# Values of a pair of heads computed with tokens on partitions, in a two-layer encoder kernel

## The chip, the cores and the metric

The kernel runs on one core of a Trainium2 chip. The metric is device time in microseconds (us), the median of several runs of the whole program. TensorE (PE in the profile; PEld is its weight load) multiplies, VectorE is DVE, ScalarE is ACT, GpSimd is POOL, and SyncE (SP) starts the transfers.

## What is computed

Two requests of 512 tokens and width 1024 pass through the same two layers: a dilated-window attention of 8 heads (stage A of the kernel), then latent attention of 16 heads (stage B), then a last norm. The change lies in the values of the second layer. Cut to what matters:

```python
kv = (rms_norm(c_kv, kv_norm_g) @ w_kv_up).reshape(B, S, B_HEADS, B_NOPE + B_V)  # 256 -> 16 * (64 + 64)
kf = concat([kv[..., :B_NOPE], k_rope])          # keys
v = kv[..., B_NOPE:]                             # values, 64 per head
s = einsum('bqhd,bkhd->bhqk', qb, kf) * scale
p = softmax(s, axis=-1)
o = einsum('bhqk,bkhd->bqhd', p, v)
```

Inputs and outputs are float32. The kernel holds each factor of a product as a rounded high part and the rest as a low part, and forms a product as three: high by high, high by low, low by high (`SPLIT_PRODUCT`).

## The kernel before, in words

A matmul here computes out = lhsT.T @ rhs: lhsT is loaded as weights (at most 128 by 128), the columns of rhs (at most 512) stream past, and the result lands in a PSUM bank of 128 partitions by 512 float32 columns.

Stage A takes the first three quarters of the span. Of it only two kinds of products matter below, since they have 128 streamed columns: L802 (24 in a row for each request and group) and L835 (between products of 256 columns of L833).

`stage_b_heads` works on the 16 heads in 8 pairs. A pair has four units, (head, request). All five engines walk one list of steps, `ORDER`, and each does its own part of each step in that order; nothing is reordered at run time. Pair 0 is written out, pairs 1 to 6 are a hardware loop, pair 7 is written out, and `LAST_STEPS` ends the work. Steps with a negative unit belong to the pair before, so two pairs overlap. The steps:

- `q_up`, `k_up`: queries and keys of the pair from the latents `cT`, dimensions on partitions, 512 tokens as columns (L1796, L1787).
- `v_up`: values of both heads and one request, 2 * 64 dimensions on partitions and 512 tokens as columns: 2 contraction tiles by 3 split products, so 6 products of 512 columns (L1804). ACT copies them to `vTb` in SBUF (L1622), which frees the PSUM bank.
- `v_turn`: four transposes of 128 by 128 (L1841) put tokens on partitions; ACT writes the high part of `v` (L1627), and DVE the low part, by subtracting it from the PSUM bank (L1719).
- `score` (L1820), `exp` (ACT L1636), `norm` (POOL L1542, the last of four on ACT L1643): softmax rows of 128 queries by 512 keys. DVE finds their maximum (L1726).
- `turn` (L1831): four transposes of the probabilities; ACT and DVE split them into `pTb` (L1647, L1737). `weigh` (L1854): probabilities by values, 2 products of 512 columns, with `v` as weights.
- `out` (L1866): a row tile of the output projection of the pair before, added to X by DVE (L1750).

Five PSUM banks form a ring that `k_up`, `q_up`, `v_up`, `score` and `out` use in turn (`ring`): a step waits until the bank's previous user has been taken (`ring_taken`). Two further banks are for transposes (`turning`), and the last collects `weigh`.

Of the kernel before, what the change touches and what calls it, by code (L numbers as in the profile page):

```python
# [12 lines left out]
ALU = mybir.AluOpType  # L13
ACT = mybir.ActivationFunctionType
AX = mybir.AxisListType

P = 128
D = 1024
KT = D // P
S = 512  # L20
NB = 2
QT = S // P
# [11 lines left out]
SPLIT_PRODUCT = ((HI, HI), (HI, LO), (LO, HI))  # L34
# [870 lines left out]
B_NOPE, B_ROPE, B_V = 64, 32, 64  # L905
# [9 lines left out]
def stage_b_in(nc, io, X, after, ident, minus_half, keep):  # L915
# [412 lines left out]
    ("weigh", -1, 0), ("score", 0, 1), ("turn", -1, 2), ("score", 0, 2), ("exp", 0, 0), ("v_turn", 0),  # L1328
# [4 lines left out]
    ("v_turn", 1), ("weigh", 0, 0), ("score", 1, 3), ("y", -1), ("turn", 0, 2), ("exp", 1, 2), ("weigh", 0, 1),  # L1333
# [36 lines left out]
TURNERS = ("turn", "v_turn")  # L1370
# [23 lines left out]
def stage_b_heads(nc, io, X, ident, minus_half, keep):  # L1394

    cT, kT, gateT = keep["cT"], keep["kT"], keep["gateT"]
    with ExitStack() as ctx:
        def sb(name, shape, dt=F32):
            return ctx.enter_context(nc.sbuf_tensor(name, shape, dt))

        def sem(name):
            return ctx.enter_context(nc.semaphore(name))
# [3 lines left out]
        vT = sb("vTb", [P, NB, S])  # L1406
# [29 lines left out]
        k_hi, q_hi = sem("k_hi"), sem("q_hi")  # L1436
# [140 lines left out]
        def _(act):  # L1577
# [8 lines left out]
            def body(p, steps):  # L1586
                for s in steps:
# [30 lines left out]
                    elif s[0] == "v_up":  # L1618
# [3 lines left out]
                        act.activation(vT[:, b, :], ps[:, :], ACT.Copy).then_inc(ring_taken[slot], 1)  # L1622
                    elif s[0] == "v_turn":
                        b = s[1]
                        n, bank, _ = turning(p, s)
                        act.wait_ge(turned, n + 1)
                        act.activation(v[:, b, :, :, 0:B_V].rearrange("p t h c -> p (t h) c"),  # L1627
                                       turn_ps[bank][:].rearrange("p (a c) -> p a c", c=B_V),
                                       ACT.Copy).then_inc(turn_hi, 1)
# [54 lines left out]
        def _(dve):  # L1684
# [4 lines left out]
            def body(p, steps):  # L1689
                for s in steps:  # L1690
# [24 lines left out]
                    elif s[0] == "v_turn":  # L1715
                        b = s[1]
                        n, bank, _ = turning(p, s)
                        dve.wait_ge(turn_hi, n + 1)
                        dve.tensor_tensor(v[:, b, :, :, B_V:2 * B_V].rearrange("p t h c -> p (t h) c"),  # L1719
                                          turn_ps[bank][:].rearrange("p (a c) -> p a c", c=B_V),  # L1720
                                          v[:, b, :, :, 0:B_V].rearrange("p t h c -> p (t h) c"),
                                          ALU.subtract).then_inc(turn_taken, 1)
# [45 lines left out]
        def _(pe):  # L1768
            def free_turning(p, s):
                n, _, used = turning(p, s)  # L1770
                if not (isinstance(p, int) and p == 0 and used == 0):
                    pe.wait_ge(turn_taken, n - 1)

            def body(p, steps):
                first = isinstance(p, int) and p == 0
                for s in steps:
# [23 lines left out]
                    elif s[0] == "v_up":  # L1800
                        b = s[1]
                        for k in range(KKV):
                            for m, (a, z) in enumerate(SPLIT_PRODUCT):
                                ins = pe.matmul(ps[:, :], wkv[a][:, k * 2 * P + P:(k + 1) * 2 * P],  # L1804
                                                cT[1][z][:, k, b * S:(b + 1) * S],
                                                start=(k == 0 and m == 0), stop=(k == KKV - 1 and m == 2))
# [27 lines left out]
                    elif s[0] == "v_turn":  # L1834
                        b = s[1]
                        free_turning(p, s)
                        _, slot, used = ring(p, ("v_up", b))
                        pe.wait_ge(ring_taken[slot], used + 1)
                        bank = turning(p, s)[1]
                        for t in range(QT):  # L1840
                            ins = pe.transpose(turn_ps[bank][:, t * P:(t + 1) * P], vT[:, b, t * P:(t + 1) * P],  # L1841
                                               ident[:, :])
                        ins.then_inc(turned, 1)
                    elif s[0] == "weigh":
                        u, kb = s[1:]
                        N = unit(p, u)
                        hd, b = UNITS[u % 4]

                        pe.wait_ge(turn_taken, turning(p, ("turn", u, kb))[0] + 1)
                        if kb == 0 and not (first and u == 0):  # L1850
                            pe.wait_ge(o_taken, N)
                        for part in (HI, LO):

                            ins = pe.matmul(o_ps[:, :], v[:, b, kb, hd, :], pT[part][:, kb % 2, :],  # L1854
                                            start=(kb == 0 and part == HI), stop=(kb == 3 and part == LO))
                        if kb == 3:
                            ins.then_inc(o_done, 1)
                    elif s[0] == "out":
                        half, i = divmod(s[1], NT)
                        b, j = divmod(i, QT)  # L1860
                        if s[1] in (0, QT):
                            pe.wait_ge(y_split, unit(p, 0) - 1 + s[1] // QT)
                        if i == 0:
                            pe.wait_ge(o_w_split, 2 * p - 1 + half)
                        for m, (a, z) in enumerate(SPLIT_PRODUCT):
                            ins = pe.matmul(ps[:, :], yT[a][:, b, j * P:(j + 1) * P],  # L1866
                                            wo[z][:, half * HALF:(half + 1) * HALF], start=(m == 0), stop=(m == 2))
                        ins.then_inc(ring_done, 1)
# [154 lines left out]
```

## Time and profile before

| what | number |
|---|---|
| median of 3 runs | 1799.57 us (1798.11 to 1801.09) |
| profiled execution, its own time | 1798.98 us |
| its span, first to last instruction | 1797.2 us |
| busy: PE, DVE, ACT, POOL | 96%, 61%, 40%, 23% |
| heads of the second layer, from about | 1352 us |
| a looped pair of heads | 51.23 us |
| busy in it: PE, DVE, ACT, POOL | 51.23, 45.98, 39.79, 38.86 us |

The busy times are of one profiled execution, so sums of durations are compared with its 1798.98 us. Matmuls are pipelined: the profile gives each a duration that overlaps the next, and what a matmul costs in a stream is read from the distance between two starts.

### The profile page before, as it was taken

How to read it: one execution, taken by the hardware profiler on the slowest of the kernel's cores; microseconds unless marked ns; L12 is line 12 of the kernel's file. 1: busy time of each engine (PE TensorE's matmuls, PEld its weight loads, DVE VectorE, ACT ScalarE, POOL GpSimd, SP SyncE). 2: the span in 40 equal slices, each digit the busy share in tenths (PEclk: the TensorE clock that was granted, in tenths of full speed). 3: DMA queues.
4: the chain of work that ended last, by engine and by line, in shares of the span. 5: the costliest groups of instructions: out<-in, count | busy, mean ns of one | idle time of the engine just before them, and what ended most of it. 6: DMA issues, size and time to landing. Idle time of an engine off the chain costs nothing. (4 is left out here: it accounts for less than half of the span.)

```text
span 1797.2 us, 24653 instructions
## 1 busy us (share of the span) xinstructions
PE 1722.1 (96%) x8720; PEld 1456.8 (81%) x8720; DVE 1104.8 (61%) x1966; ACT 724.7 (40%) x1465; POOL 409.2 (23%) x328
## 2 busy tenths in 40 slices
PE   6999999999999999999999999689997999999995
PEld 5888888888888888888888888579786888888883
DVE  5354355355456455455545546553887889898996
ACT  5323323323322322322222231342216877877774
POOL 1001001001001000100100100221005777777764
PEclk9999999999999999999999999899998999999998
DMA  4112111111112011112111110021100000000002
GB/s 164 48 35 71 36 36 67 35 41 59 35 35 70 23 47 58 35 35 70 34 36 47 47 50 10 0 90 35 49 0 27 27 27 26 26 26 26 6 7 111
DMA packets 23241, 76.75 MB, mean 43 GB/s; under 512 B 3088, under 2 KB 3216, under 8 KB 22928
## 3 DMA queue, kind: packets, MB, share of 16 engines
q1 hardware_dynamic: 23184, 75.98, 12.4%
q8 instruction: 37, 0.61, 0.1%
q14 instruction: 20, 0.16, 0.0%
HBM read 71.77 MB, written 4.19 MB: 42 GB/s over the span
## 5 line engine op out<-in xcount | busy, mean ns | idle before, releaser
L754 PE MATMUL bankA<-hTh,wh 128*128 128x512 f32 x1280 | 504.5, 394 | 0.4 <-DVE hTl L504 0.4
L754 PE MATMUL bankA<-hTl,wh 128*128 128x512 f32 x1280 | 498.6, 390 | 0.0
L754 PE MATMUL bankA<-hTh,wl 128*128 128x512 f32 x1280 | 498.6, 389 | 0.0
L754 PEld LDWEIGHTS bankA<-hTh,wl 128*128 128x128 f32 x1280 | 240.3, 188 | 50.8
L754 PEld LDWEIGHTS bankA<-hTh,wh 128*128 128x128 f32 x1280 | 240.4, 188 | 48.3 <-issue 1.1
L754 PEld LDWEIGHTS bankA<-hTl,wh 128*128 128x128 f32 x1280 | 240.6, 188 | 47.0
L304 POOL TENSOR_TENSOR prob<-prob,wt_blk 128x1024 f32<-128x1024 f32 x16 | 32.3, 2021 | 1053.6 <-DVE wt_blk L643 1053.6
L554 DVE TENSOR_TENSOR qk<-bankA,qk 128x512 fp32r<-128x512 f32 x96 | 66.4, 692 | 287.1 <-ACT qk L370 286.8
L370 ACT ACTIVATE qk<-bankA 128x512 fp32r<-128x512 f32 x96 | 57.2, 596 | 366.8 <-PE bankA L754 366.8
L530 DVE TENSOR_TENSOR wl<-raw,wh 128x1024 fp32r<-128x1024 f32 x78 | 103.1, 1322 | 14.5 <-ACT wh L340 12.9
L1542 POOL TENSOR_TENSOR probb<-probb,inv 128x512 f32<-128x512 f32 x96 | 100.0, 1042 | 43.5 <-DVE inv L1733 37.6
L655 DVE TENSOR_TENSOR X<-bankA,X 128x512 f32<-128x512 f32 x128 | 83.1, 684 | 39.0 <-PE bankA L853 39.0
L389 ACT ACTIVATE prob<-prob,negmax 128x256 f32<-128x256 f32 x128 | 63.5, 497 | 94.4 <-DVE negmax L621 94.4
L537 DVE TENSOR_TENSOR pTl<-bankA,pTh 128x512 fp32r<-128x512 f32 x64 | 42.8, 688 | 91.8 <-ACT pTh L354 91.8
L1737 DVE TENSOR_TENSOR pTbl<-bankC,pTbh 128x512 fp32r<-128x512 f32 x128 | 87.1, 685 | 17.7 <-ACT pTbh L1647 16.1
L1636 ACT ACTIVATE probb<-bankC,negmaxb 128x512 f32<-128x512 f32 x128 | 87.6, 688 | 10.2 <-DVE negmaxb L1726 9.0
L1647 ACT ACTIVATE pTbh<-bankC 128x512 fp32r<-128x512 f32 x128 | 75.4, 596 | 31.7 <-PE bankC L1831 31.1
L1726 DVE TENSOR_REDUCE negmaxb<-bankC 128x1 f32<-128x512 f32 x128 | 86.2, 680 | 1.3 <-PE bankC L1820 1.0
L1750 DVE TENSOR_TENSOR X<-bankC,X 128x512 f32<-128x512 f32 x128 | 84.2, 680 | 3.2 <-PE bankC L1866 2.0
L340 ACT ACTIVATE wh<-raw 128x1024 fp32r<-128x1024 f32 x80 | 84.3, 1054 | 0.1
L1831 PEld LDWEIGHTS bankC<-ident,probb 128*128 128x128 f32 x512 | 63.7, 142 | 19.0 <-issue 3.9
L1831 PE MATMUL bankC<-ident,probb 128*128 128x128 f32 x512 | 76.1, 274 | 2.3 <-ACT probb L1643 2.1
(212 smaller groups left out, 3461.7 us busy)
## 6 DMA issues: line engine op xcount, KB each, us to landing
raw<-a_w_in SPq DMA_DIRECT2D x80, 512.0 KB, 3.3
bias<-alibi SPq DMA_DIRECT2D x8, 512.0 KB, 3.3
raw_out<-a_w_out SPq DMA_DIRECT2D x8, 512.0 KB, 4.1
gateT<-b_w_gate SPq DMA_DIRECT2D x8, 512.0 KB, 4.0
raw_o<-b_w_out SPq DMA_DIRECT2D x16, 256.0 KB, 2.6
raw_q<-b_w_q SPq DMA_DIRECT2D x8, 384.0 KB, 3.9
X<-x_prompt SPq DMA_DIRECT2D x4, 512.0 KB, 5.4
X<-x_sample SPq DMA_DIRECT2D x4, 512.0 KB, 8.7
```

The source lines that it names most:

```text
L340: act.activation(w[HI][:, slot, :], raw[:, slot, :], ACT.Copy).then_inc(w_hi, 1)
L530: dve.tensor_tensor(w[LO][:, slot, :], raw[:, slot, :], w[HI][:, slot, :], ALU.subtract).then_inc(w_split, 1)
L554: dve.tensor_tensor(lo, ps, hi, ALU.subtract).then_inc(proj_taken[b], 1)
L655: dve.tensor_tensor(X[:, n, cols], banks[r % len(banks)][:, :], X[:, n, cols], ALU.add).then_inc(row_taken, 1)
L754: ins = pe.matmul(proj_ps[b][:, :], w[a][:, slot, k * P:(k + 1) * P], hT[c][:, k, b * S:(b + 1) * S], start=(i == 0), stop=(i == last))
L1542: pool.tensor_tensor(tile, tile, inv[:, u, t:t + 1].to_broadcast([P, S]), ALU.mult).then_inc(prob_ready, 1)
L1636: act.activation(prob[:, u % 2, t, :], ps[:, :], ACT.Exp, bias=negmax[:, u, t:t + 1], accum_out=total[:, u, t:t + 1]).then_inc(ring_taken[ ...
L1647: act.activation(pT[HI][:, kb % 2, :], turn_ps[turning(p, s)[1]][:, :], ACT.Copy).then_inc(turn_hi, 1)
L1726: dve.tensor_reduce(negmax[:, u, t:t + 1], ps[:, :], AX.X, ALU.max, negate=True).then_inc(negmax_ready, 1)
L1737: dve.tensor_tensor(pT[LO][:, kb % 2, :], turn_ps[turning(p, s)[1]][:, :], pT[HI][:, kb % 2, :], ALU.subtract).then_inc(turn_taken, 1)
L1750: dve.tensor_tensor(X[:, i, cols], ps[:, :], X[:, i, cols], ALU.add).then_inc(ring_taken[slot], 1)
L1831: ins = pe.transpose(turn_ps[bank][:, t * P:(t + 1) * P], prob[:, u % 2, t, kb * P:(kb + 1) * P], ident[:, :])
```

## The change

`v_up` now computes the values with tokens on partitions. The latents are the weights, 128 tokens at a time, and the 128 columns of the two heads' value weights are streamed. For each request 4 token tiles by 2 contraction tiles by 3 split products make 24 products of 128 columns, each token tile into its own 128 columns of one bank of the ring. ACT writes the high part of `v` and DVE the low part straight from that bank, so DVE and no longer ACT frees it. `v_turn`, `vTb` and the copy to it are gone. `weigh` of the first unit of each request waits for DVE's part.

```diff
-    ("weigh", -1, 0), ("score", 0, 1), ("turn", -1, 2), ("score", 0, 2), ("exp", 0, 0), ("v_turn", 0),
+    ("weigh", -1, 0), ("score", 0, 1), ("turn", -1, 2), ("score", 0, 2), ("exp", 0, 0),
...
-TURNERS = ("turn", "v_turn")
+TURNERS = ("turn",)
...
-                        act.activation(vT[:, b, :], ps[:, :], ACT.Copy).then_inc(ring_taken[slot], 1)
-                    elif s[0] == "v_turn":
...
                         act.activation(v[:, b, :, :, 0:B_V].rearrange("p t h c -> p (t h) c"),
-                                       turn_ps[bank][:].rearrange("p (a c) -> p a c", c=B_V),
-                                       ACT.Copy).then_inc(turn_hi, 1)
+                                       ps[:].rearrange("p (a c) -> p a c", c=B_V), ACT.Copy).then_inc(v_hi, 1)
...
-                    elif s[0] == "v_turn":
+                    elif s[0] == "v_up":
                         b = s[1]
-                        n, bank, _ = turning(p, s)
-                        dve.wait_ge(turn_hi, n + 1)
+                        dve.wait_ge(v_hi, p * 2 + b + 1)
                         dve.tensor_tensor(v[:, b, :, :, B_V:2 * B_V].rearrange("p t h c -> p (t h) c"),
-                                          turn_ps[bank][:].rearrange("p (a c) -> p a c", c=B_V),
+                                          ps[:].rearrange("p (a c) -> p a c", c=B_V),
                                           v[:, b, :, :, 0:B_V].rearrange("p t h c -> p (t h) c"),
-                                          ALU.subtract).then_inc(turn_taken, 1)
+                                          ALU.subtract).then_inc(ring_taken[slot], 1)
...
-                        for k in range(KKV):
-                            for m, (a, z) in enumerate(SPLIT_PRODUCT):
-                                ins = pe.matmul(ps[:, :], wkv[a][:, k * 2 * P + P:(k + 1) * 2 * P],
-                                                cT[1][z][:, k, b * S:(b + 1) * S],
-                                                start=(k == 0 and m == 0), stop=(k == KKV - 1 and m == 2))
+                        for t in range(QT):
+                            tok = slice(b * S + t * P, b * S + (t + 1) * P)
+                            for k in range(KKV):
+                                for m, (a, z) in enumerate(SPLIT_PRODUCT):
+                                    ins = pe.matmul(ps[:, t * P:(t + 1) * P], cT[1][z][:, k, tok],
+                                                    wkv[a][:, k * 2 * P + P:(k + 1) * 2 * P],
+                                                    start=(k == 0 and m == 0), stop=(k == KKV - 1 and m == 2))
...
+                        if kb == 0 and u in (0, 1):
+                            _, v_slot, v_used = ring(p, ("v_up", b))
+                            pe.wait_ge(ring_taken[v_slot], v_used + 1)
```

On PE, in the loop over pairs, at the first `v_up` before (L1787 is `k_up`, L1804 `v_up`, L1820 the first `score`; out<-streamed, weights):

```order
L1787 MATMUL bankC<-ckvTh,wkvl 128x512
L1781 REGISTER_ALU
L1804 MATMUL bankC<-ckvTh,wkvh 128x512
L1804 MATMUL bankC<-ckvTl,wkvh 128x512
L1804 MATMUL bankC<-ckvTh,wkvl 128x512
...
L1781 REGISTER_ALU
L1812 REGISTER_ALU
L1820 MATMUL bankC<-kTh,qTh 128x512
```

The same place now (L1779 is `k_up`, L1798 `v_up`, L1814 `score`):

```order
L1779 MATMUL bankC<-ckvTh,wkvl 128x512
L1773 REGISTER_ALU
L1798 MATMUL bankC<-wkvh,ckvTh 128x128
L1798 MATMUL bankC<-wkvh,ckvTl 128x128
L1798 MATMUL bankC<-wkvl,ckvTh 128x128
...
L1773 REGISTER_ALU
L1806 REGISTER_ALU
L1814 MATMUL bankC<-kTh,qTh 128x512
```

The three rows of `v_up` stand twice in a row before, and eight times now; weights and streamed operand have changed places, and the columns are 128.

On DVE, in the same loop, from the low part of the second request's keys (L1697, L1699) on, before; L1726 are the maxima of `score`, L1737 a low part of turned probabilities, and L1719 the low part of the values:

```order
L1699 TENSOR_TENSOR kTl<-bankC,kTh 64x512
L1725 REGISTER_ALU
L1726 TENSOR_REDUCE negmaxb<-bankC 128x1
L1725 REGISTER_ALU
L1726 TENSOR_REDUCE negmaxb<-bankC 128x1
L1736 REGISTER_ALU
L1737 TENSOR_TENSOR pTbl<-bankC,pTbh 128x512
L1725 REGISTER_ALU
L1726 TENSOR_REDUCE negmaxb<-bankC 128x1
L1719 TENSOR_TENSOR v<-bankC,v 128x8x64
```

The same place now (L1692 keys, L1711 values, L1718 maxima, L1729 probabilities):

```order
L1692 TENSOR_TENSOR kTl<-bankC,kTh 64x512
L1711 TENSOR_TENSOR v<-bankC,v 128x8x64
L1717 REGISTER_ALU
L1718 TENSOR_REDUCE negmaxb<-bankC 128x1
L1717 REGISTER_ALU
L1718 TENSOR_REDUCE negmaxb<-bankC 128x1
L1728 REGISTER_ALU
L1729 TENSOR_TENSOR pTbl<-bankC,pTbh 128x512
```

The values' subtraction has moved ahead of three maxima and one low part of probabilities; it is the same instruction on the same number of elements.

## Rows read from the trace of the kernel before

**Rows 1.** The page: busy us of each engine (share, instructions).

```profile
PE 1722.1 (96%) x8720; PEld 1456.8 (81%) x8720; DVE 1104.8 (61%) x1966; ACT 724.7 (40%) x1465; POOL 409.2 (23%) x328
```

**Rows 2.** Windows: stage A, pair 0, first and last looped pair.

```profile
core 0: us, PE busy (x) PEld busy (x) DVE busy (x) ACT busy (x) POOL busy (x), PEclk, DMA share, GB/s
...
173.00:178.00 5.00, 5.00 (x43) 4.84 (x42) 0.27 (x1) 1.56 (x4) 0.00 (x0) 1.00 0.20 81
...
1380.00:1400.00 20.00, 16.62 (x83) 11.81 (x82) 13.67 (x31) 17.21 (x38) 16.08 (x14) 1.00 0.10 35
...
1406.53:1457.76 51.23, 51.23 (x261) 42.46 (x260) 45.98 (x87) 39.79 (x81) 38.86 (x33) 1.00 0.08 24
...
1662.69:1713.93 51.24, 51.24 (x262) 42.46 (x260) 46.09 (x87) 39.79 (x81) 39.00 (x33) 1.00 0.03 11
```

**Rows 3.** Waits, 1400 to 1745 us: the longest of all.

```profile
POOL probb L1542 <- DVE inv L1733: 29.4, 45, 2.0
```

**Rows 4.** Timeline of a looped pair: start us, us, engine, line.

```profile
1406.53 0.40 PE L1804 MATMUL bankC<-ckvTh,wkvh 128*128 128x512 f32 x1
...
1406.76 0.39 PE L1804 MATMUL bankC<-ckvTl,wkvh 128*128 128x512 f32 x1
...
1407.91 0.40 PE L1820 MATMUL bankC<-kTh,qTh 96*128 96x512 f32 x1
...
1408.11 0.60 ACT L1622 ACTIVATE vTb<-bankC 128x512 f32<-128x512 f32 x1 [0.18 <-PE bankC L1804]
...
1410.90 0.60 PE L1841 MATMUL bankC<-ident,vTb 128*128 128x128 f32 x4
...
1411.57 0.40 PE L1854 MATMUL bankC<-pTbl,v 128*128 128x512 f32 x1
...
1412.17 0.59 ACT L1627 ACTIVATE v<-bankC 128x512 fp32r<-128x512 f32 x1
...
1412.79 0.69 DVE L1719 TENSOR_TENSOR v<-bankC,v 128x512 fp32r<-128x512 f32 x1
...
1412.86 0.48 PE L1820 MATMUL bankC<-kTh,qTh 96*128 96x512 f32 x1
```

**Rows 5.** Timeline, same pair, PE: the second `v_up`.

```profile
1420.37 0.48 PE L1804 MATMUL bankC<-ckvTh,wkvh 128*128 128x512 f32 x1
1420.69 0.40 PE L1804 MATMUL bankC<-ckvTl,wkvh 128*128 128x512 f32 x1
...
1421.85 0.40 PE L1866 MATMUL bankC<-woh,yTbh 128*128 128x512 f32 x1
```

**Rows 6.** Timeline, stage A, PE: 24 products of 128 columns.

```profile
173.81 0.22 PE L802 MATMUL bankA<-pTh,valh 128*128 128x128 f32 x1
173.87 0.28 PE L802 MATMUL bankA<-pTl,valh 128*128 128x128 f32 x1
...
176.32 0.28 PE L802 MATMUL bankA<-pTh,vall 128*128 128x128 f32 x1
176.44 1.06 PE L767 MATMUL bankA<-ident,prob 128*128 128x128 f32 x8
```

**Rows 7.** Timeline, stage A, PE: 128 columns among 256, then 512.

```profile
88.82 0.22 PE L835 MATMUL bankA<-qk 128*128 128x128 f32 x1
88.88 0.34 PE L833 MATMUL bankA<-qk 128*128 128x256 f32 x1
...
89.58 0.45 PE L754 MATMUL bankA<-hTh,wh 128*128 128x512 f32 x1
89.87 0.40 PE L754 MATMUL bankA<-hTl,wh 128*128 128x512 f32 x1
```

**Rows 8.** The chain that ended last: where it leaves PE, pair 0.

```profile
1378.67 0.45 PE bankC L1831 x4
```

**Rows 9.** Groups by form: busy us, mean ns of one.

```profile
L1841 PE MATMUL bankC<-ident,vTb 128*128 128x128 f32 x64 | 9.6, 272 | 0.0
...
L802 PEld LDWEIGHTS bankA<-pTh,vall 128*128 128x128 f32 x128 | 24.6, 192 | 0.0
```

More of the change, by code:

```diff
@@ L1332 @@
     ("out", 0), ("turn", 0, 0), ("v_up", 1), ("out", 1), ("turn", 0, 1), ("score", 1, 2), ("rope", 1, 0), ("out", 2),
-    ("v_turn", 1), ("weigh", 0, 0), ("score", 1, 3), ("y", -1), ("turn", 0, 2), ("exp", 1, 2), ("weigh", 0, 1),
+    ("weigh", 0, 0), ("score", 1, 3), ("y", -1), ("turn", 0, 2), ("exp", 1, 2), ("weigh", 0, 1),
     ("out", 3), ("turn", 0, 3), ("norm", 1, 1), ("score", 2, 0), ("weigh", 0, 2), ("out", 4), ("norm", 1, 2),
@@ L1405, in stage_b_heads @@
         v = sb("v", [P, NB, QT, 2, 2 * B_V], F32R)
-        vT = sb("vTb", [P, NB, S])
         prob = sb("probb", [P, 2, QT, S])
@@ L1435, in stage_b_heads @@
         ring_taken = [sem(f"ring_taken{i}") for i in range(RING)]
-        k_hi, q_hi = sem("k_hi"), sem("q_hi")
+        k_hi, q_hi, v_hi = sem("k_hi"), sem("q_hi"), sem("v_hi")
         rope_parts, rope_sum, rope_hi, rope_split = sem("rope_parts"), sem("rope_sum"), sem("rope_hi"), sem("rope_split")
@@ L1620, in body @@
                         act.wait_ge(ring_done, n + 1)
-                        act.activation(vT[:, b, :], ps[:, :], ACT.Copy).then_inc(ring_taken[slot], 1)
-                    elif s[0] == "v_turn":
-                        b = s[1]
-                        n, bank, _ = turning(p, s)
-                        act.wait_ge(turned, n + 1)
                         act.activation(v[:, b, :, :, 0:B_V].rearrange("p t h c -> p (t h) c"),
-                                       turn_ps[bank][:].rearrange("p (a c) -> p a c", c=B_V),
-                                       ACT.Copy).then_inc(turn_hi, 1)
+                                       ps[:].rearrange("p (a c) -> p a c", c=B_V), ACT.Copy).then_inc(v_hi, 1)
                     elif s[0] == "exp":
@@ L1714, in body @@
                                                  ALU.subtract).then_inc(ring_taken[slot], 1)
-                    elif s[0] == "v_turn":
+                    elif s[0] == "v_up":
                         b = s[1]
-                        n, bank, _ = turning(p, s)
-                        dve.wait_ge(turn_hi, n + 1)
+                        dve.wait_ge(v_hi, p * 2 + b + 1)
                         dve.tensor_tensor(v[:, b, :, :, B_V:2 * B_V].rearrange("p t h c -> p (t h) c"),
-                                          turn_ps[bank][:].rearrange("p (a c) -> p a c", c=B_V),
+                                          ps[:].rearrange("p (a c) -> p a c", c=B_V),
                                           v[:, b, :, :, 0:B_V].rearrange("p t h c -> p (t h) c"),
-                                          ALU.subtract).then_inc(turn_taken, 1)
+                                          ALU.subtract).then_inc(ring_taken[slot], 1)
                     elif s[0] == "score":
@@ L1833, in body @@
                         ins.then_inc(turned, 1)
[L1834 to L1843, printed above, removed]
                     elif s[0] == "weigh":
```

## The prediction

> **What bounds the kernel now.** I read the page first: PE is busy 96% of the span [rows 1], so PE is the first suspect, but that is a mean over three stages. The windows view splits the stage that the change touches. A looped pair of heads takes 51.23 us, the first as the last, six in all; in each PE is busy for the whole 51.23 us at the full granted clock (1.00, so 2.4 GHz), DVE for 45.98, ACT for 39.79 and POOL for 38.86 [rows 2]. Then the waits over these pairs: the longest is POOL's, 29.4 us in total for DVE's reciprocals, and no row of the view has PE as the one who waits [rows 3]. Since a busy PE need not be PE at its peak (each duration overlaps the next), I also read the distances between starts in the timeline: 0.23 us from one 512-column product to the next [rows 4], with no holes. So in the looped pairs PE alone sets the pace: what it is given more costs as much, and what another engine is spared is worth nothing. Only pair 0 differs: between 1380 and 1400 us PE is busy 16.62 of 20 us, so 3.38 us of it are waits [rows 2].
>
> **The change part by part.** Durations of PE rows are not used as prices: a 512-column product shows 0.39 us and costs 0.23. I take starts.
>
> *First `v_up` of a pair.* Before, six products from 1406.53 to 1407.91 us: 1.38 us [rows 4]. Now 24 products of 128 columns, each with its own weights. Stage A has this very form: 128 by 128 weights, 128 streamed columns, the same split in three, 24 in a row. From 173.81 to 176.44 us they take 2.63 us; from the second to the last start there are 22 steps in 2.45 us, 0.111 us each [rows 6]. Four times as many instructions thus don't cost four times as much (a quarter of the columns each), but 1.9 times, since a step doesn't fall below 0.111 us. A 512-column product behind a 128-column one takes 0.29 us to the next start instead of 0.23 [rows 7]: +0.06. Sum: 2.63 + 0.06 - 1.38 = +1.31 us.
>
> *Second `v_up`.* It stands behind four transposes, and took 1.48 us (1420.37 to 1421.85), the first step being 0.32 instead of 0.23 [rows 5]. Now 2.63 + 0.06, and 0.05 more because the first step, 0.06 in [rows 6], is likely a full 0.111 behind another 128-column instruction: 2.74 - 1.48 = +1.26 us.
>
> *The transposes.* From the first of four (1410.90) to the second 512-column product behind them (1411.57) it is 0.67 us, where that product alone would take 0.23: a group costs 0.44 us [rows 4], and two go: -0.88. Priced by their duration, 272 ns each [rows 9], four would be 1.09 us; the starts say that they overlap. The Trainium skill (TensorE: Matmul & The Clock Gate, Part 4: PE-mode transpose) gives a transpose about 275 ns in a kernel's context, which matches that duration but not the cost: 64 of them would free 17.6 us by it, against 16 groups by 0.44 = 7.0 us by the starts.
>
> *ACT and DVE.* ACT loses a copy of 0.60 us per `v_up` (`vTb` at 1408.11); its write of `v`, 0.59, and DVE's subtraction, 0.69, stay, only earlier [rows 4]. Worth nothing: neither is waited for, and ACT has 11 us of slack in a pair, DVE 5 [rows 2]. The new wait: DVE stands at its part of `v_up` until ACT has written the high part, and behind it in DVE's queue are the maxima of the scores and low parts of probabilities, for which ACT and PE wait. At the first `v_up` DVE is behind anyway. At the second it may idle some 0.6 us. PE's cover is the ring: the first `v_up`'s bank is next wanted by the fifth ring step, the score at 1412.86. Now the products end near 1407.91 + 1.31 = 1409.2, ACT and DVE need 0.59 + 0.69 and a short queue, so the bank is free by about 1411; wanted at 1412.86 + 1.31 - 0.44 = 1413.7 us. The wait of `weigh` for DVE's part lies further off still. With a longer pair DVE gets slack, too. I take zero; without that cover it would be the second rival.
>
> *Sum.* A pair: 1.31 + 1.26 - 0.88 = +1.69 us. Seven pairs (six looped, and pair 7, whose `v_up`s stand in the same full stream): +11.8 us. In pair 0 both `v_up`s stand ahead of the waits: the chain runs through PE up to 1378.67 us [rows 8] and then through ACT and DVE, so the delay mostly carries on, but ACT's two spared copies (1.2 us) may shorten what follows: between +0.5 and +1.7, I take +1.1, the middle. Together +12.9 us on the profiled execution's 1798.98 us (1.8 us over its span): 1811.9 us. The median of the runs is 0.6 us higher, so 1812.5 us, +0.7%.
>
> *Bounds of the one price that matters.* For a step s of a 128-column product a pair costs 48 s + 0.12 (two exits of 0.06) + 0.05 - 2.86 - 0.88. Below: the 128-column product among those of 256 is followed after 0.06 us [rows 7], which gives -0.69 us a pair, -5.5 us in all. Above: the weight load's own duration, 192 ns [rows 9], if loads didn't overlap at all: +5.6 a pair, +45 us. I take 0.111, since it is the same form and length of stream; both others are further off.
>
> **The rivals.**
>
> 1. *The weight loads hide.* With the latents as weights a load could slip under the products before it, so that a step falls to 0.06 us: 1799.57 - 5.5 = 1794 us, not slower but faster. It decides from a step below 0.074 us (3.57 us over 48 steps). For it: the 0.06 of [rows 7]. Against: there the next load is paid for in the longer product that follows, and 22 steps of the bare stream show 0.111 [rows 6]. The Trainium skill (TensorE: Matmul & The Clock Gate, Back-to-back issue gap) states about 81 ns for each 128-column product in a stream of loads and products, and 131 for 512 columns. By 81 ns a pair would cost about 0.3 us more, an estimate of +2.5 us in all, 1802 us, within what counts as no change; the trace disagrees at both widths (111 and 230 ns here).
>
> 2. *A new wait.* DVE's wait at `v_up` reaches PE, through a ring bank that comes free late or scores whose maxima come late. At worst ACT's 0.60 and DVE's 0.69 are paid for in full at each `v_up`: 16 by 1.29 = 20.6 us on top, 1833 us. For it: DVE is busy 90% of a pair, and the instruction now stands ahead of three maxima. Against: the 2.7 us of spare time computed above, and 5 us of slack in each pair [rows 2].
>
> 3. *The clock drops* in the stream of small products. The clock was 1.00 over the 5 us that hold the 24 of stage A [rows 2]; I see no reason. At half the clock 16 blocks of 2.7 us would cost some 43 us more: 1855 us.
>
> **How the numbers follow.** A measurement of this kernel can tell about 0.2%, 3.6 us, from no change. The forecast has 0.84. The first rival has 0.07: 0.03 for a step under 0.065 us, which makes it faster by more than that, and 0.04 for one of 0.065 to 0.083, within it (0.45 us a pair either way). The second has 0.07, mostly with a part of its price, the third 0.02. So faster 0.03, same 0.04, slower 0.93. The range: 1811.9 to 1813.1 by pair 0, some 1.6 us either way if each of 16 blocks is off by 0.1 us, and as much for the runs' spread; at a step of 0.1 us it would be about 1809. I take 1807 to 1818, the upper end with a third of an us of new waiting per `v_up`.
>
> **What would show it right or wrong.** In the looped pairs a period of 52.9 us, the same in all six, with PE still busy throughout; 24 starts at the new `v_up` in 2.6 to 2.7 us, 0.111 apart; no wait of PE for DVE's values or a ring bank; ACT at about 38.6 us per pair and DVE unchanged near 46. A step clearly off 0.111 us makes the price wrong; a period longer than 52.9 with holes in PE's starts behind `v_up` speaks for the second rival; a clock below 1.00 there for the third. The forecast is wrong as a whole if the period is 51.2 us or less.

## The result, and the profile after

The changed kernel takes 1814.58 us, the median of 4 runs (1812.90 to 1815.07), against 1799.61 us of the kernel before in the same comparison (4 runs): a ratio of 1.0084, with an interval of 1.0072 to 1.0095. It is 15.0 us slower where the prediction said 12.9. The profiled execution took 1814.16 us with a span of 1812.3 us, so the two traces, which are compared below, lie 15.1 us apart in their spans.

The page's busy line, which answers to [rows 1]:

```profile
PE 1737.2 (96%) x8944; PEld 1476.4 (81%) x8944; DVE 1105.3 (61%) x1966; ACT 716.0 (40%) x1449; POOL 408.7 (23%) x328
```

PE has 224 instructions more (16 `v_up` with 18 products more each, less 16 groups of four transposes: 288 - 64) and is busy 15.1 us longer, as much as the span has grown. ACT's 16 spared copies are there too, 8.7 us less. They bought nothing. Where in the program the time went is read from the windows view (pair 0's second part, then the first, second and last looped pair; each looped window from one first `v_up` to the next), which answers to [rows 2]:

```profile
1380.00:1403.00 23.00, 19.66 (x99) 14.33 (x99) 16.32 (x35) 19.15 (x42) 17.42 (x15) 1.00 0.10 31
1409.47:1462.48 53.01, 53.01 (x290) 44.78 (x288) 46.04 (x87) 38.70 (x79) 38.79 (x33) 1.00 0.08 23
1462.48:1515.42 52.94, 52.94 (x289) 44.77 (x288) 46.04 (x87) 38.70 (x79) 38.75 (x33) 1.00 0.07 23
1674.26:1727.21 52.95, 52.95 (x289) 44.77 (x288) 46.14 (x87) 38.71 (x79) 38.92 (x33) 1.00 0.03 10
```

A looped pair takes 52.95 us instead of 51.23, PE is busy for all of it at the full granted clock, DVE is where it was, and ACT has lost the 1.1 us of two copies. The loss is 1.71 us in five of the six and 1.78 us in the first. The starts of PE's rows give the whole account, between four points that both traces have:

| stretch | before, us | after, us | difference |
|---|---|---|---|
| span's start to the first product of the heads | 1354.45 | 1355.49 | +1.04 |
| from there to the first `v_up` of pair 1 | 52.08 | 53.98 | +1.90 |
| six looped pairs | 307.40 | 317.74 | +10.34 |
| first `v_up` of pair 7 to the end | 83.27 | 85.09 | +1.82 |
| sum | 1797.20 | 1812.30 | +15.10 |

The first row is ahead of anything that the change touches. PE's instructions up to there are the same, and the traces show where their starts part: at changes of TensorE's granted clock. Within the first 19 us, where the clock rises to 1.00 at 18.0 us before and at 19.2 after, the difference grows from 0.08 to 0.54 us. Near 1148 us, where the clock comes back from 0.50 to 1.00 at 1147.8 and at 1149.0, it grows by another 0.37. The same window before, then after (1.25 us, PE busy throughout, granted clock 0.99 and 0.50):

```profile
1147.80:1149.05 1.25, 1.25 (x13) 1.25 (x13) 0.30 (x1) 0.60 (x1) 0.00 (x0) 0.99 0.05 13
1147.80:1149.05 1.25, 1.25 (x8) 1.25 (x7) 0.25 (x1) 0.18 (x1) 0.00 (x0) 0.50 0.00 0
```

The rest, 0.1 us in sum, comes at three more such changes between 1185 and 1286 us.

In the waits view of 1415 to 1745 us PE again has no row at all. Its longest rows (engine, line, who is waited for: us in total, times, longest):

```profile
ACT pTbh L1640 <- PE bankC L1825: 29.7, 42, 1.2
POOL probb L1541 <- DVE inv L1725: 27.5, 49, 2.0
ACT v L1621 <- PE bankC L1798: 22.7, 13, 2.0
```

POOL's row is the one of [rows 3]. ACT's third row is new: ACT now stands at `v_up` until all 24 products are through, up to 2.0 us each time; in these pairs PE doesn't wait for anything that is late by it (in pair 0 it does, see `e5_act_copy`).

The timeline of the new first `v_up` (start us, duration, engine, line), which answers to [rows 4] and has the form of [rows 6]:

```profile
1462.48 0.22 PE L1798 MATMUL bankC<-wkvh,ckvTh 128*128 128x128 f32 x1
1462.54 0.27 PE L1798 MATMUL bankC<-wkvh,ckvTl 128*128 128x128 f32 x1
...
1464.99 0.27 PE L1798 MATMUL bankC<-wkvl,ckvTh 128*128 128x128 f32 x1
1465.10 0.44 PE L1814 MATMUL bankC<-kTh,qTh 96*128 96x512 f32 x1
1465.31 0.60 ACT L1621 ACTIVATE v<-bankC 128x512 fp32r<-128x512 f32 x1 [1.42 <-PE bankC L1798]
...
1465.39 0.40 PE L1814 MATMUL bankC<-kTl,qTh 96*128 96x512 f32 x1
...
1466.11 0.69 DVE L1711 TENSOR_TENSOR v<-bankC,v 128x512 fp32r<-128x512 f32 x1
...
1469.69 0.48 PE L1814 MATMUL bankC<-kTh,qTh 96*128 96x512 f32 x1
```

24 starts in 2.62 us: 0.06 for the first step, 22 steps in 2.45 us (0.111 each), and 0.11 to the score, whose own step is 0.29. With 0.06 for that, less the 1.38 us of [rows 4], it is +1.30 us. ACT's row, DVE's and the last show the bank of the ring: ACT and DVE have taken it at 1466.80 (1466.11 + 0.69), and the score that wants it starts at 1469.69. It comes free 2.9 us early.

The second `v_up`, behind four transposes, which answers to [rows 5]:

```profile
1477.21 0.31 PE L1798 MATMUL bankC<-wkvh,ckvTh 128*128 128x128 f32 x1
1477.36 0.28 PE L1798 MATMUL bankC<-wkvh,ckvTl 128*128 128x128 f32 x1
...
1479.93 0.45 PE L1853 MATMUL bankC<-woh,yTbh 128*128 128x512 f32 x1
1480.21 0.40 PE L1853 MATMUL bankC<-wol,yTbh 128*128 128x512 f32 x1
```

2.72 + 0.05 - 1.48 = +1.29 us; its first step is 0.15, in place of 0.06.

### The profile page after: what moved, and what is told of

The parts are those of the page before. It is cut to its first block and busy times, and to the rows that moved or that the text cites. A ratio compares the mean times of both kernels' runs of the same rounds, so it can differ in the third digit from the quotient of the medians.

```text
span 1812.3 us, 25035 instructions
## 1 busy us (share of the span) xinstructions
PE 1737.2 (96%) x8944; PEld 1476.4 (81%) x8944; DVE 1105.3 (61%) x1966; ACT 716.0 (40%) x1449; POOL 408.7 (23%) x328
## 5 line engine op out<-in xcount | busy, mean ns | idle before, releaser
L530 DVE TENSOR_TENSOR wl<-raw,wh 128x1024 fp32r<-128x1024 f32 x78 | 103.1, 1322 | 14.5 <-ACT wh L340 12.9
L1729 DVE TENSOR_TENSOR pTbl<-bankC,pTbh 128x512 fp32r<-128x512 f32 x128 | 87.1, 686 | 22.3 <-ACT pTbh L1640 20.4
L1718 DVE TENSOR_REDUCE negmaxb<-bankC 128x1 f32<-128x512 f32 x128 | 85.5, 680 | 1.3 <-PE bankC L1814 1.1
```

The source lines that it names most:

```text
L530: dve.tensor_tensor(w[LO][:, slot, :], raw[:, slot, :], w[HI][:, slot, :], ALU.subtract).then_inc(w_split, 1)
L1718: dve.tensor_reduce(negmax[:, u, t:t + 1], ps[:, :], AX.X, ALU.max, negate=True).then_inc(negmax_ready, 1)
L1729: dve.tensor_tensor(pT[LO][:, kb % 2, :], turn_ps[turning(p, s)[1]][:, :], pT[HI][:, kb % 2, :], ALU.subtract).then_inc(turn_taken, 1)
```

## The experiments

The theory: PE sets the pace of the looped pairs, a product of 128 columns costs 0.111 us there because its weights are new each time, a group of four transposes gives back 0.44 us, and nothing that ACT or DVE does differently reaches PE. The rivals: transposes priced by their duration, products priced by their columns, and a hidden wait or relief on ACT or DVE. All the kernels below but one (`e7_before`) are edits of the changed kernel; the ratios are to the kernel before. Each period is that of the looped pairs, from their starts.

**The price of the transposes: `e1_turns`.** Four transposes of the identity, read by nobody, ahead of each `v_up` on PE alone:

```diff
+                        for t in range(QT):
+                            pe.transpose(ps[:, t * P:(t + 1) * P], ident[:, :], ident[:, :])
                         for t in range(QT):
                             tok = slice(b * S + t * P, b * S + (t + 1) * P)
```

> The changed kernel with four transposes of the identity put back on PE ahead of each values product, into the same bank, overwritten by the products; nothing else waits for them. Theory (PE's stream alone sets the pace, a group of four costs what its starts show): a looped pair of heads goes from 52.95 us by 2 x 0.36 to 0.44 to 53.7 to 53.8 us, and the time from 1814.6 by 5.8 to 7.0 to about 1821 us. Rival (a transpose costs its duration of 0.27 us): 2 x 1.09, 55.1 us a pair, about 1832 us. Rival (the time grew by a new wait behind the values product, with PE having room): under 0.2 us a pair more, about 1815 to 1816 us.

Measured: 1822.11 us, ratio 1.0124 (1.0103 to 1.0144), a pair of 53.88 us, 0.934 more than after. The timeline of PE at a first `v_up`:

```profile
1464.58 0.60 PE L1795 MATMUL bankC<-ident 128*128 128x128 f32 x4
1464.94 0.31 PE L1800 MATMUL bankC<-wkvh,ckvTh 128*128 128x128 f32 x1
1465.08 0.27 PE L1800 MATMUL bankC<-wkvh,ckvTl 128*128 128x128 f32 x1
```

The four start within 0.36 us, and the first step of the product behind them is 0.14 instead of 0.06. Over the pair a group costs 0.467 us in this place, ahead of products of 128 columns. The two removed groups stood ahead of products of 512: there the lag of the trace after behind the one before falls, in the second looped pair, from 6.03 to 5.60 us at the first and from 6.91 to 6.46 at the second. That is 0.88 us per pair, as reckoned. Priced by durations (1.09 a group) the pair would have grown by 2.2 us here: that rival falls.

**The number of products: `e2_third`.** Only one of the three split products, so 8 per `v_up` in place of 24; the values lose their low parts:

```diff
-                                for m, (a, z) in enumerate(SPLIT_PRODUCT):
+                                for m, (a, z) in enumerate(SPLIT_PRODUCT[:1]):
...
-                                                    start=(k == 0 and m == 0), stop=(k == KKV - 1 and m == 2))
+                                                    start=(k == 0 and m == 0), stop=(k == KKV - 1 and m == 0))
```

> The changed kernel with only the high by high product of each three, so 8 products of 128 columns for each values step instead of 24; the two others are left out, so the values lose their low parts. Theory (each 128-column product costs 0.111 us of PE's stream): 16 fewer at each of two steps, a looped pair from 52.95 down by 3.55 to 49.4 us, and 8 x 3.55 = 28.4 us in all, about 1786 us. If ACT, DVE or a bank of the ring then becomes the limit, the pair stops above 49.4 with holes in PE's starts. Rival (the new wait for DVE's part is what costs): the wait stays, the pair shrinks by clearly less, to 50.5 us or more.

Measured: 1786.73 us, ratio 0.9927 (0.9907 to 0.9947). The windows view of a looped pair:

```profile
1455.30:1504.67 49.37, 49.37 (x257) 41.19 (x256) 45.47 (x87) 38.49 (x79) 38.80 (x33) 1.00 0.07 24
```

32 products fewer, 3.57 us less: 0.1117 us each, and PE is still without a wait in a pair that is 1.9 us shorter than before. So the engines beside PE had room for a shorter pair, and the whole of a product's step is paid on PE.

**The number of columns: `e3_256`.** The same 24 products, with 256 streamed columns in place of 128: the keys' and the values' weights side by side, so what lands in `v` is not the values.

```diff
-                                    ins = pe.matmul(ps[:, t * P:(t + 1) * P], cT[1][z][:, k, tok],
-                                                    wkv[a][:, k * 2 * P + P:(k + 1) * 2 * P],
+                                    ins = pe.matmul(ps[:, (t % 2) * 2 * P:(t % 2 + 1) * 2 * P], cT[1][z][:, k, tok],
+                                                    wkv[a][:, k * 2 * P:(k + 1) * 2 * P],
```

> The changed kernel with 256 streamed columns in each of the 24 products (the keys' and the values' weights side by side) in place of 128, two token tiles after two others in the same halves of the bank, so the values are not the values. It prices a product of 256 columns in this place. Theory (a 128-column product is held at 0.111 us by its weight load, not by its columns; stage A's 256-column products step by 0.127): +0.016 x 24 at each step, a looped pair 53.7 us, the time +6, about 1821 us. Rival (columns cost in proportion, 0.222 us): +2.66 at each step, 58.3 us a pair, about 1857 us.

Measured: 1817.40 us, ratio 1.0097 (1.0077 to 1.0118), a pair of 53.35 us, 0.41 more than after. The last products of a first `v_up`, and the score behind:

```profile
1412.72 0.28 PE L1798 MATMUL bankC<-wkvh,ckvTh 128*128 128x256 f32 x1
1412.84 0.28 PE L1798 MATMUL bankC<-wkvh,ckvTl 128*128 128x256 f32 x1
1412.96 0.28 PE L1798 MATMUL bankC<-wkvl,ckvTh 128*128 128x256 f32 x1
1413.08 0.40 PE L1814 MATMUL bankC<-kTh,qTh 96*128 96x512 f32 x1
1413.32 0.40 PE L1814 MATMUL bankC<-kTl,qTh 96*128 96x512 f32 x1
```

A step is 0.120 us: twice the columns cost 8% more, half of what was expected (0.016 us per product); stage A's products of 256 columns step by 0.120 as well (L797), not by 0.127. So the 0.111 is not a price of columns. With 512 columns a step is 0.23, close to twice that of 256, and the trace after has 0.134 and 0.173 at 288 and 384 columns (L1273, in the stage ahead of the heads), as if columns counted there. At 128 something else is the floor; what fits is the load of the weights, which every product here has of its own, but no run separates it from another cost per instruction. This is why the change lost: at the rate of the 512-column products 128 columns would take 0.058 us, and they take 0.111.

**DVE's new place: `e4_dve_late`.** DVE's subtraction goes back to where `v_turn` stood in its order; ACT and PE stay as changed.

```diff
-    ("weigh", -1, 0), ("score", 0, 1), ("turn", -1, 2), ("score", 0, 2), ("exp", 0, 0),
+    ("weigh", -1, 0), ("score", 0, 1), ("turn", -1, 2), ("score", 0, 2), ("exp", 0, 0), ("v_low", 0),
...
-    ("weigh", 0, 0), ("score", 1, 3), ("y", -1), ("turn", 0, 2), ("exp", 1, 2), ("weigh", 0, 1),
+    ("v_low", 1), ("weigh", 0, 0), ("score", 1, 3), ("y", -1), ("turn", 0, 2), ("exp", 1, 2), ("weigh", 0, 1),
...
-                    elif s[0] == "v_up":
+                    elif s[0] == "v_low":
...
+                        n, slot, used = ring(p, ("v_up", b))
+                        ps = ring_ps[slot]
```

> The changed kernel with DVE's subtraction of the values moved back to where it stood in DVE's order before the change (behind three maxima and one low part of probabilities; behind one maximum and a row tile of the output at the second request). Theory (no wait of PE comes from the subtraction's place): a looped pair stays at 52.95 us and the time at 1814.6 within 1 us. Rival (part of the 15 us is DVE standing at the values step): it falls, at most by 0.6 us a step, to as low as 1805 us. A third way: the bank of the ring comes free too late for the fifth step behind and PE waits there, up to 0.5 us a step, as high as 1822 us.

Measured: 1820.46 us, ratio 1.0113 (1.0096 to 1.0130), a pair of 53.84 us, 0.89 more than after. It went a third way. The one row of PE's waits from 1415 to 1745 us, and then the timeline at one of them:

```profile
PE bankC L1816 <- DVE v L1713: 4.1, 7, 0.6
```

```profile
1470.68 0.60 PE L1827 MATMUL bankC<-ident,probb 128*128 128x128 f32 x4
1471.07 0.68 DVE L1713 TENSOR_TENSOR v<-bankC,v 128x512 fp32r<-128x512 f32 x1
1471.88 0.49 PE L1816 MATMUL bankC<-kTh,qTh 96*128 96x512 f32 x1 [0.60 <-DVE v L1713]
```

The score wants the ring's bank 0.35 us behind the transposes, at 1471.03, and DVE gives it back at 1471.75. The values now sit in a bank of the ring until DVE has its low part, whereas before they were copied out at once and turned in a bank of their own. So the wait of the second rival exists; the place that the change gave DVE's part is what keeps it from PE, with the 2.9 us seen above.

**ACT's relief: `e5_act_copy`.** The copy into `vTb` put back beside the new write, read by nobody:

```diff
+        vT = sb("vTb", [P, NB, S])
...
+                        act.activation(vT[:, b, :], ps[:, :], ACT.Copy)
                         act.activation(v[:, b, :, :, 0:B_V].rearrange("p t h c -> p (t h) c"),
```

> The changed kernel with ACT's copy of the values bank to SBUF put back, ahead of its write of the high part; nobody reads the copy. It delays DVE's part and the freeing of the bank by 0.6 us at each values step. Theory (only PE's stream counts, ACT's relief was worth nothing): a looped pair stays at 52.95 us, the time at 1814.6 within 1 us. Rival (the spared ACT time is a gain that the 15 us hide): the time rises by up to 0.6 x 16 = 9.6 to 1824 us, with waits of PE.

Measured: 1814.08 us, ratio 1.0080 (1.0062 to 1.0099), a pair of 52.95 us, as after; ACT's busy time in a pair is back from 38.70 to 39.54. In the loop the spared copies are worth nothing. In pair 0, though, this kernel's trace has PE waiting for POOL's low part of the queries twice:

```profile
1370.67 0.47 PE L1816 MATMUL bankC<-kTh,qTh 96*128 96x512 f32 x1 [0.50 <-POOL qTl L1534]
...
1383.29 0.47 PE L1816 MATMUL bankC<-kTh,qTh 96*128 96x512 f32 x1 [0.16 <-POOL qTl L1534]
```

Pair 0 is 0.4 us longer than after. The first of these waits is in the trace after as well. The waits view doesn't list it there, because the duration given to the product ahead reaches up to the score; the starts show it: the step into this score is 0.89 us here, 0.41 after and 0.23 before. The rows after (ACT's write of `v`, ACT's and POOL's parts of the queries, the score):

```profile
1367.67 0.60 ACT L1621 ACTIVATE v<-bankC 128x512 fp32r<-128x512 f32 x1 [1.43 <-PE bankC L1798]
1368.29 0.63 ACT L1615 ACTIVATE qTh<-rope 32x512 fp32r<-32x512 f32 x1
1369.07 1.28 POOL L1533 TENSOR_TENSOR qTl<-rope,qTh 32x512 fp32r<-32x512 f32 x1 [1.97 <-ACT qTh L1615]
...
1370.49 0.47 PE L1814 MATMUL bankC<-kTh,qTh 96*128 96x512 f32 x1
```

The queries' parts before, where the score follows at 1368.28:

```profile
1366.03 0.63 ACT L1616 ACTIVATE qTh<-rope 32x512 fp32r<-32x512 f32 x1 [0.16 <-POOL rope L1527]
1366.80 1.28 POOL L1534 TENSOR_TENSOR qTl<-rope,qTh 32x512 fp32r<-32x512 f32 x1 [0.80 <-ACT qTh L1616]
```

The score starts 0.14 or 0.15 us behind the end of POOL's part in this kernel, after and in seven more of the edited kernels, and 0.20 behind it before. ACT's part of these queries (the step `rope`) stands behind ACT's instruction at `v_up`, which waits for the last product of the values. Before, the copy was over early and ACT then still waited 0.16 us for POOL; now ACT stands 1.43 us for the 24 products, its write ends at 1368.27, and the queries follow at once, too late for PE. A second ACT instruction at `v_up` makes the same wait longer. The kernel before had just one there, the copy, as the changed kernel has one, the write; the spared one is further down. So nothing was shortened on the way that pair 0 waits for, and the longer `v_up` put a new wait on it.

**The kernel before once more: `e7_before`.** It was run as a kernel of its own, for the +1.04 us ahead of the heads.

> The kernel before, once more, for its profile. The changed kernel's second layer began 1.0 us later than the one before in the two profiles (first product of the heads at 1355.5 against 1354.5 us), though nothing ahead of it was changed. If that is the spread of single executions, this one may begin anywhere from 1354.4 to 1356; if the changed program causes it, at 1354.5.

Measured: 1799.15 us in its one run. The first product of the heads starts at 1354.56 us, against 1354.45 in the first trace of this kernel. The kernels with changed heads have it at 1355.49 (after), 1355.79, 1354.76, 1355.75, 1355.94 and 1355.25 (`e1_turns` to `e5_act_copy`), and 1354.43 to 1355.88 (the four below). So it is not a matter of the heads' own work, in which these kernels differ, and not always there. As in the comparison above, the traces part at changes of the granted clock: it first rises to 1.00 at 18.0 and 18.2 us in the two traces of the kernel before and between 18.4 and 20.4 us in the others, and later drops don't last equally long in all of them. Whether that comes from the program's form or from the spread of executions was not settled.

**Two pairs in one step: `e6_two_pairs`.** If columns up to 256 are nearly free, the values of two pairs can be computed at once: 24 products of 256 columns for two pairs, in every second pair, and no transposes. By the steps above two pairs should take less than in the kernel before. The core of the edit (the larger `v`, the loads and the shared buffers of queries that make room for it are left out):

```diff
-    ("turn", -1, 1), ("k_up", 1), ("v_up", 0), ("rope", 0, 1), ("y", -3), ("y", -2), ("score", 0, 0),
+    ("turn", -1, 1), ("k_up", 1), ("v_up", 0, 0), ("v_up", 0, 1), ("rope", 0, 1), ("y", -3), ("y", -2), ("score", 0, 0),
...
+            and not (PAR[0] and s[0] == "v_up")]
...
+                with eng.Fori(1, B_PAIRS - 2, 2) as p:
+                    PAR[0] = 1
                     body(p, steps_b(True, True))
+                    PAR[0] = 0
+                    body(p + 1, steps_b(True, True))
```

> Values of two pairs of heads in one step, at every second pair: 24 products of 256 columns for each request, into two banks of the ring, no transposes; the loop over pairs is unrolled twice, the value weights of two pairs are loaded and split together, and to make room the queries of the two heads share a buffer for the first request. Theory (PE's stream alone; 256 columns cost 2.93 us for 24, worked out from the kernel with 256 columns): two pairs take 2 x 47.49 + 2 x 2.93 = 100.8 us against 102.47 before, so 4 x 1.6 = 6.5 us less than before, about 1793 us, and 21 us less than the changed kernel. Rival (the work that is now bunched in every second pair, or the shared buffer, makes PE wait): two pairs take 102 us or more, 1798 us or more.

Measured: 1798.21 us, the median of 11 runs, ratio 0.9993 (0.9984 to 1.0002). The windows view of two pairs, and PE's waits from 1400 to 1760 us:

```profile
1458.92:1560.98 102.06, 101.80 (x529) 84.42 (x528) 91.76 (x173) 77.29 (x157) 77.60 (x65) 1.00 0.08 24
```

```profile
PE bankC L1855 <- ACT probb L1666: 1.2, 1, 1.2
PE bankC L1844 <- POOL qTl L1562: 0.5, 3, 0.2
PE bankC L1872 <- DVE pTbl L1759: 0.2, 1, 0.2
```

Two pairs take 102.06 us, against 102.47 before and 105.89 after: 16 us off the changed kernel in all, and 0.4 us per two pairs off the one before, where 1.6 had been expected. The missing 1.2 us are mostly holes in the pairs without a `v_up`, ahead of `score(0,0)`, `score(1,0)` and `weigh(0,0)`: their steps between starts are 0.55, 0.60 and 0.50 us where 0.23, 0.36 and 0.23 would do, together 0.83 us. (The first row of the waits stands once, outside the repeated pairs.) The time that `v_up` took on PE had covered the way of the queries through DVE, POOL and ACT; where it is gone, PE arrives early.

**Three attempts to close the holes: `e8_two_pairs_order`, `e9_two_pairs_weigh`, `e10_two_pairs_queries`.** Each gives the pairs without values an order of their own:

```diff
+ORDER_ODD = [s for s in ORDER if s[0] != "v_up"]
+ORDER_ODD = moved(ORDER_ODD, ("score", 0, 0), ("weigh", -1, 0))
+ORDER_ODD = moved(ORDER_ODD, ("y", -4), ("rope", 0, 1))
+ORDER_ODD = moved(ORDER_ODD, ("weigh", 0, 0), ("score", 1, 3))
```

`moved(order, step, behind)` puts a step behind another. The second kernel leaves the middle move out; the third has `("q_up", 0, 1)` behind `("fold", -2)` in its place.

> The kernel with the values of two pairs in one step, with three steps moved in the pairs that compute no values: the first score behind the first weighing of the pair before, the fourth low part of gated outputs on POOL behind the second rotary step, and the first weighing behind the last score of the second unit. In the trace of that kernel PE waited there, some 0.3 us at each place, about 1 us in each such pair, and two pairs took 102.05 us where PE's own stream was 100.8. Theory (what PE was no longer given there had covered the way of the queries over POOL; with something else put in between, the holes close): two pairs near 101.0 us, four odd pairs 1 us shorter each, about 1794 us, 0.3% under the kernel before. Rival (PE now runs at the pace of DVE and POOL in those pairs and the waits move to other places): two pairs stay at 101.8 us or more, about 1797.5 us or more.

> The last kernel without the middle one of its three moves (the fourth low part of gated outputs is back ahead of the second rotary step). That move put three copies of ACT in a row, 1.80 us, ahead of the exponentials, and PE then waited 0.8 us for a bank of the ring. Theory (that move alone made the new hole, the two others closed theirs): odd pairs lose some 0.55 us against the first kernel with two pairs, two pairs take about 101.5 us, the time about 1796 us, 0.2% under the kernel before. Rival (in pairs without a values step PE is held by the way over ACT, DVE and POOL in any order): two pairs stay at 102 us, the time at 1798 us or more.

> The last kernel with one step moved in the pairs without a values step: the queries of the first head's second request come ahead of the keys of the first request, so the way of these queries over DVE, POOL, ACT and POOL starts 1.4 us of PE's work earlier, ahead of the score for which PE waited 0.7 us. Theory (the values step had covered that way, and what covers it now is the keys): the hole of 0.7 us closes, two pairs take 101.0 to 101.4 us, the time about 1796 us, some 0.2% under the kernel before. Rival (in those pairs PE is held by the other engines in any order): the wait shows at another step, two pairs stay at 101.8 us or more, the time at 1798 us or more.

Measured, 11 runs each: 1800.92 us, ratio 1.0009 (1.0000 to 1.0018); 1799.26, ratio 0.9999 (0.9990 to 1.0008); 1802.91, ratio 1.0019 (1.0010 to 1.0028). None is faster than the kernel before. In each the hole went elsewhere. In `e8_two_pairs_order` two pairs take 102.76 us: ACT has three copies in a row, the exponentials stand behind them, and PE waits for these (the timeline of ACT, then PE's row in the waits view of 1400 to 1760 us):

```profile
1516.22 1.80 ACT L1696 ACTIVATE yTbh<-yb 64x512 fp32r<-64x512 f32 x3
```

```profile
PE bankC L1856 <- ACT probb L1671: 3.3, 4, 0.8
```

In `e9_two_pairs_weigh` two pairs take 102.02 us, about as in `e6_two_pairs`, and the hole has gathered ahead of `score(1,0)`: the step into it is 1.04 us, where it was 0.60. In `e10_two_pairs_queries` two pairs take 102.9 us: no score waits for the queries any more, but DVE, which has them to do first, is late with the probabilities. One row of each, PE's timeline:

```profile
1515.36 0.50 PE L1855 MATMUL bankC<-kTh,qTh 96*128 96x512 f32 x1 [0.43 <-POOL qTl L1573]
```

```profile
1514.55 0.49 PE L1884 MATMUL bankC<-pTbh,v 128*128 128x512 f32 x1 [1.61 <-DVE pTbl L1771]
```

Of the versions that compute the values in full none clearly beats the kernel before; `e6_two_pairs` equals it within what can be measured, and is 0.9% faster than the changed kernel.

## Why the prediction was right or wrong

- *PE alone sets the pace of the looped pairs.* It held: PE is busy 52.95 of 52.95 us, and each edit of PE's work alone (`e1_turns`, `e2_third`, `e3_256`) came back in the period with no wait.
- *0.111 us per product of 128 columns, from stage A.* It held: 22 steps of 0.111 in the trace after, 0.1117 per product by `e2_third`. The Trainium skill (TensorE: Matmul & The Clock Gate, Back-to-back issue gap) gives about 81 ns at 128 columns; the runs disagree, and the measurement decides. The first rival, a step of 0.06 us, is gone with it: 0.06 is only the first step of a stream behind a 512-column product. The formula of the bounds, 48 s and so on, gives 1.76 us at this step, 0.07 more than the sum, since it counts that short first step as a full one; the step at which the change breaks even stays near 0.075.
- *The two `v_up` and the transposes.* +1.30 and +1.29 us came where +1.31 and +1.26 stood; the removed transposes gave back 0.43 and 0.45 us, where 0.44 stood for each. Together a looped pair lost 1.71 us where 1.69 was forecast.
- *A new wait.* None reached PE in the looped pairs, as forecast: the bank is free 4.3 us behind the start of the first `v_up` (forecast about 4.5) and wanted 7.2 us behind it (forecast 7.2). But `e4_dve_late` shows what the prediction did not say: this cover rests on DVE's place in the order, and without that place the wait costs 0.89 us per pair. In pair 0 a new wait did reach PE, by a way that the prediction had put at nothing: through ACT.
- *Pair 0: the step that missed.* The prediction had +1.1 us, the middle of +0.5 and +1.7, on the ground that two copies spared on ACT may shorten what follows, and that ACT's write of `v` is not waited for. It was +1.90, above the upper end. From the first `v_up` to the transposes ahead of the second it was +1.13 where 1.31 - 0.44 = 0.87 stood; the 0.26 more are the wait for the queries behind ACT's write (`e5_act_copy`). From there to the first wait that both traces list (the product at 1381.82 before, 1384.76 after) it was +0.67, where 1.26 - 0.44 = 0.82 stood: before, PE lost 0.1 us ahead of its second `v_turn`. From there on pair 0 takes 24.71 us in both, and its waits are those of before: the three longest are 0.84, 0.67 and 0.56 us against 0.84, 0.68 and 0.57. So ACT's spared time shortened nothing, and PE's delay carried on in full. The last 0.10 us is ahead of the first `v_up`, in a stretch with a granted clock of 0.72 instead of 0.73. In the loop, too, `e5_act_copy` finds the relief to be worth nothing.
- *What was not in the sum:* +1.04 us ahead of the heads, where the granted clock rose later. No step spoke of it, and it is about half of the 2.2 us by which the profiles' 15.1 exceed 12.9; pair 0 is another 0.8 of them. So the forecast of the total came out close with these two terms short by 1.8 us. What is left is a few tenths in the looped pairs (10.34 against 10.14) and in pair 7 with the tail (1.82 against 1.69).
- *The clock* stayed at 1.00 in all looped pairs; the third rival, a drop in the stream of small products, falls.

## What to carry to other kernels

Before a product is turned round to save transposes, count the products: with a fresh weight load each, 128 columns cost 0.111 us, 256 cost 0.120 and 512 cost 0.23, so the same arithmetic in four times as many narrow products took nearly twice as long, and four transposes gave back only 0.44 us. Price both from distances of starts in a stream of the same form, not from durations: the starts also show a wait that the overlap of durations hides from the waits view, as in pair 0. And read off every engine's order whether the spared work stood at the place that is waited for, and what stands behind the work that now ends later. Where PE has no wait, its work covers the others' latencies: taking work out of PE gains less than its price (0.4 of 1.6 us per two pairs in `e6_two_pairs`), and moving steps by hand moved the hole.

## What was not expected of the hardware

- Twice the streamed columns (256 for 128) cost 0.009 us per product, and behind 256 columns the 512-column product takes its usual 0.24 us to the next start, instead of 0.29 behind 128.
- In the trace after, at a granted clock of 0.50, transposes (128 columns, from 1176.5 us on) and products of 256 columns (from 1144.6 us on) step alike by 0.213 us, where at 1.00 they step by 0.109 and 0.120, and products of 512 columns by 0.427 in place of 0.227. So the floor doubles when the clock halves.
- Over 11 runs of `e9_two_pairs_weigh` time and clock went together: the four with a mean granted clock of 0.986 or 0.987 took 1796.86 to 1797.83 us, the seven with 0.983 or 0.984 took 1798.96 to 1800.57. In its one profile the clock was 1.00 in the looped pairs and 0.73 from 1765 to 1795 us, where PE is busy 12 of 30 us; whether that stretch is what differs between the runs is not shown.
